# Reordering the opening of a hybrid decoder step: in-projection in halves, skip diagonals loaded, pooled sums and evictions moved

## The edit

In block 0 the first four column tiles of the in-projection are computed over all of k before the other four; their evictions, the send of `u` and its return move ahead of other work. The skip diagonals `H8` are built on the host and loaded by GpSimd's queue, behind the send of `u`, and VectorE no longer computes them. The ring, the transposes of block 1 and ScalarE's list follow the new order: block 1's in-projection is cut in two around `within_chunks(0)`, and `gelu_y(0)` stands ahead of the evictions of block 1's `v`. On VectorE the sum into `KB` stands ahead of `pool_sums(0)`. The second half of `w_out` is loaded after block 0's gate input has landed, the first half ahead of two reciprocal roots.

```diff
     turns_in(0, range(4, 8))
+    turns_tr1(1, (0, 1))
     turn(("k",), s_kd, 1, 2)
-    turns_tr1(1, range(4))
+    turns_tr1(1, (2, 3))
...
-        for n in range(4, 12):
+        for n in range(4, 8):
             x1_load(n)
         u_out(0)
         u_in(0)
+        for n in range(8, 12):
+            x1_load(n)
...
-                e.wait_ge(s_h8, 2)
+                e.wait_ge(s_h8, 16)
...
-            for m in range(8):
-                o = bank(m) if m < 4 else rb(("i", 0, m))
-                ins = e.matmul(o, lhsT=w_in[:, k, m * 128:(m + 1) * 128], rhs=hT[:, k, :], start=(k == 0), stop=(k == 7))
+            for m in range(4):
+                ins = e.matmul(bank(m), lhsT=w_in[:, k, m * 128:(m + 1) * 128], rhs=hT[:, k, :], start=(k == 0), stop=(k == 7))
                 if k == 7:
                     ins.then_inc(s_i)
+        for m in range(4, 8):
+            for k in range(8):
+                ins = e.matmul(rb(("i", 0, m)), lhsT=w_in[:, k, m * 128:(m + 1) * 128], rhs=hT[:, k, :], start=(k == 0), stop=(k == 7))
+            ins.then_inc(s_i)
...
         for c in range(4):
+            if c == 2:
+                norm1_tr(1, 0)
+                norm1_tr(1, 1)
...
-        norm1_tr(1, 0)
-        norm1_tr(1, 1)
         chunk_states(0)
         norm1_tr(1, 2)
         norm1_tr(1, 3)
-        in_proj(1, range(8))
+        in_proj(1, range(4))
         within_chunks(0)
+        in_proj(1, range(4, 8))
+        from_states(0)
         norm1_tr(2, 0)
         norm1_tr(2, 1)
-        from_states(0)
...
+        evac_in(0, range(4))
         for n in range(4, 8):
             square1(n)
...
-        evac_in(0, range(8))
         normed1(4)
-        for c in range(4):
-            if c == 2:
-                normed1(5)
+        normed1(5)
+
+        def evac_b8(c):
             e.wait_ge(s_gtr, c + 1)
             e.activation(out=B8[:, 4 * c:4 * c + 4, :, :, :].rearrange("p q r a n -> p (q r) a n"),
                          in_=bank(2 * (c % 2), 2).rearrange("p (a x n) -> p x a n", a=2, n=64), func=AF.Copy).then_inc(s_bst)
+
+        evac_in(0, range(4, 8))
+        evac_b8(0)
+        evac_b8(1)
+        evac_tr1(1, 0)
+        evac_tr1(1, 1)
+        evac_b8(2)
+        evac_b8(3)
+        normed1(6)
+        normed1(7)
         e.wait_ge(s_kmm, 1)
...
-        evac_tr1(1, 0)
-        normed1(6)
-        evac_tr1(1, 1)
-        normed1(7)
         evac_tr1(1, 2)
         evac_tr1(1, 3)
         for n in range(8, 12):
             square1(n)
-        e.wait_ge(s_t8, 16 * T8)
-        e.activation(out=T8m[:, 0::2], in_=T8s[:, :, 0::2, :].rearrange("p j g h -> p g j h"), func=AF.Copy).then_inc(s_t8a)
         evac_in(1, range(4))
         normed1(8)
         normed1(9)
+        e.wait_ge(s_t8, 16 * T8)
+        e.activation(out=T8m[:, 0::2], in_=T8s[:, :, 0::2, :].rearrange("p j g h -> p g j h"), func=AF.Copy).then_inc(s_t8a)
+        gelu_y(0)
         evac_in(1, range(4, 8))
         evac_tr1(2, 0)
         normed1(10)
         evac_tr1(2, 1)
         normed1(11)
-        gelu_y(0)
         evac_tr1(2, 2)
         evac_tr1(2, 3)
         evac_pool(0)
...
-        e.wait_ge(s_idb, 16)
-        skip_diagonals(0, 8)
-
...
-        skip_diagonals(8, 24)
...
-        e.wait_ge(s_zero, 5)
-        pool_sums(0)
-
         e.wait_ge(s_kmm, 1)
         e.wait_ge(s_dkl, 2)
...
-        e.wait_ge(s_v, o.n[s_v])
+        e.wait_ge(s_zero, 5)
+        pool_sums(0)
         pool_less(0)
...
+        e.wait_ge(s_um, 128)
+        e.dma_start(out=H8[:], in_=h8_d).then_inc(s_h8, 16)
         e.dma_start(out=pool_w[:], in_=k3(pool_w_d)).then_inc(s_poolw, 16)
         e.dma_start(out=w_glu[:], in_=k3(w_glu_d)).then_inc(s_wglu, 16)
...
+        e.wait_ge(s_kmm, 1)
+        e.dma_start(out=w_out[:, 0:4, :], in_=k3(w_out_d)[:, 0:4, :]).then_inc(s_wout, 16)
         for n in range(8, 12, 2):
             inv1(n, 2)
-        e.wait_ge(s_kmm, 1)
-        e.dma_start(out=w_out[:, 0:4, :], in_=k3(w_out_d)[:, 0:4, :]).then_inc(s_wout, 16)
...
         halo(1)
+        inv1(SAMP1)
         e.wait_ge(s_t8m, 1)
         e.wait_ge(s_t8a, 1)
+        e.wait_ge(s_ygu, 16)
         e.dma_start(out=w_out[:, 4:8, :], in_=k3(w_out_d)[:, 4:8, :]).then_inc(s_wout, 16)
-        inv1(SAMP1)
```

More of the change, by code:

```diff
@@ L32 @@
 TL = NS + 4
-V_G1, V_PS, V_DS, V_CW, V_CB, V_IC, V_IO, V_HP, V_IE, V_D8, V_G2 = 0, 8, 12, 16, 148, 192, 256, 320, 321, 338, 370
-NV = 378
+V_G1, V_PS, V_DS, V_CW, V_CB, V_IC, V_IO, V_HP, V_IE, V_G2 = 0, 8, 12, 16, 148, 192, 256, 320, 321, 338
+NV = 346
 SP_ARE, SP_AIM, SP_LDT, SP_BRE, SP_BIM, SP_CRE, SP_CIM = 0, 16, 32, 48, 304, 560, 816
@@ L69, in build_program @@
     s5p_d = din("s5p", [128, NSP])
+    h8_d = din("h8", [128, 8, 4, 128])
     h0_d = din("h0", [128, 2, NQ, NS])
@@ L1236, in _ @@
         TS(out=ps2, in0=V(V_PS, 4), scalar1=2.0, scalar2=None, op0=ALU.mult).then_inc(o.up(s_ps2))
-        def skip_diagonals(c0, n):
-            TT(out=H8[:].rearrange("p x k m -> p (x k) m")[:, c0:c0 + n], in0=identb[:].unsqueeze(1).broadcast_to([128, n, 128]),
-               in1=V(V_D8 + c0, n).unsqueeze(2).broadcast_to([128, n, 128]), op=ALU.mult).then_inc(o.up(s_h8))
-        e.wait_ge(s_idb, 16)
-        skip_diagonals(0, 8)
         e.wait_ge(s_sin, 2)
@@ L1694, in _pack_inputs @@
     vecs[:, V_G2:V_G2 + 8] = A(inp["norm_ffn_g"])[0].reshape(8, 128).T
-    vecs[:, V_D8:V_D8 + 32] = np.tile(skip.transpose(2, 1, 0).reshape(16, 32), (8, 1))
+    h8 = np.zeros((8, 16, 8, 4, 8, 16), f32)
+    for j in range(8):
+        for h in range(16):
+            h8[j, h, :, :, j, h] = skip[:, :, h].T
     dk = np.zeros((32, 4, 4, 2, 16), f32)
@@ L1716, in _pack_inputs @@
         "vecs": vecs, "g3b": row(inp["norm_final_g"]),
-        "dk": dk.reshape(32, 512), "ident": np.eye(128, dtype=f32), "s5p": s5p,
+        "dk": dk.reshape(32, 512), "ident": np.eye(128, dtype=f32), "s5p": s5p, "h8": h8.reshape(128, 8, 4, 128),
     }
```

## The program it belongs to

```python
h = _rmsnorm(x, norm_mix_g)
proj = h @ w_in                                  # (l, 1024) @ (1024, 1024)
u, v = proj[..., :D_S5], proj[..., D_S5:]
y_s5, new_re, new_im = _s5_mixer(u, ...)         # complex diagonal scan, Re(C h) + D u, GELU, GLU
y_pool, new_pool = _pool_mixer(v, ...)           # windows 2/4/8/16: mean minus token, per-group map
x = x + jnp.concatenate([y_s5, y_pool], axis=-1) @ w_out
h = _rmsnorm(x, norm_ffn_g)
y_ffn, new_conv = _conv_ffn(h, conv_buf, ffn_w_up, ffn_conv_w, ffn_conv_b, ffn_w_down)
x = x + y_ffn
...
y = jnp.real(jnp.einsum('ghp,nlgp->nlgh', c, h)) + d_skip * uf
y = jax.nn.gelu(y.reshape(n, l, D_S5), approximate=False)
y = y * jax.nn.sigmoid(y @ w_glu)
```

## Baseline

| what | value |
|---|---|
| median of 3 runs | 739.34 us (737.84 to 740.01) |
| the profiled execution's own time | 742.19 us |
| its span on the slowest core | 741.2 us (cores 729.2 to 741.2) |
| TensorE matmul busy | 658.4 us, 89% of the span |
| VectorE busy | 475.4 us, 64% |
| ScalarE busy | 404.3 us, 55% |
| GpSimd busy | 184.8 us, 25% |
| TensorE busy, 46.4 to 62.1 us | 4.47 of 15.7 us, granted clock 0.68 |
| TensorE busy, 82.8 to 101.2 us | 5.83 of 18.4 us, granted clock 0.68 |

### One profiled run, no edit

One profiled execution on the slowest core, in us unless ns is written; L12 is line 12 of the kernel. 1 busy time (PEld: TensorE's weight loads), 2 busy tenths in 40 slices (PEclk: granted clock), 3 DMA queues, 4 the chain that ended last, 5 costly groups with the idle time before them and its releaser, 6 DMA issues.

```text
span 741.2 us, 12299 instructions; the slowest of 8 cores (729.2 to 741.2 us)
## 1 busy us (share of the span) xinstructions
PE 658.4 (89%) x4464; PEld 319.9 (43%) x4464; DVE 475.4 (64%) x459; ACT 404.3 (55%) x613; POOL 184.8 (25%) x181
## 2 busy tenths in 40 slices
PE   0666758989788898999999999999999999999995
PEld 0334525445444344444444444444444444444442
DVE  6998849679883664587777677777777642243222
ACT  5987475664839645776776766667664211111111
POOL 2542310100311121534434343232332210000000
PEclk9997969999999899999999999999999999999999
DMA  8956745392795330764454342221200633234311
GB/s 238 337 98 188 134 130 183 114 256 64 188 254 181 128 143 30 163 146 118 100 122 121 85 114 76 68 86 58 86 0 1 203 117 114 89 114 146 112 59 57
DMA packets 38410, 92.99 MB, mean 125 GB/s; under 512 B 5456, under 2 KB 15552, under 8 KB 38320
## 3 DMA queue, kind: packets, MB, share of 16 engines
q1 hardware_dynamic: 32064, 80.52, 34.6%
q0 software_dynamic: 6288, 11.70, 9.1%
HBM read 78.60 MB, written 22.96 MB: 137 GB/s over the span
## 4 chain that ended last, share of the span: by engine, by line
PE 80%; DMA 9%; ACT 3%; issue 3%; SPq 3%; DVE 1%; POOL 0%; ACTq 0%; DVEq 0%; POOLq 0%
PE ps L821 42%; PE ps L867 21%; PE ps L666 5%; PE ps L593 5%; DMA um<-sb_uJ 3%; DMA sb_x<-x 2%; PE ps L683 2%; PE ps L654 2%; DMA sb_stg<-w_in 2%; SPq L405 1%; DMA x<-sb_x 1%; ACT sb_h L987 1%; ACT sb_hT L899 1%; PE ps L572 1%; PE ps L608 1%
## 5 line engine op out<-in xcount | busy, mean ns | idle before, releaser
L821 PE MATMUL ps<-sb_h,sb_w_up 128*128 128x512 bf16 x1408 | 315.8, 379 | 3.4 <-ACT sb_h L987 3.4
L1372 DVE SCALAR_TENSOR_TENSOR sb_cvt<-ps,sb_vecs,sb_cvt 128x1023 f32<-128x1023 f32 (+1 forms) x88 | 112.8, 1282 | 93.4 <-ACT sb_cvt L1153 93.4
L821 PEld LDWEIGHTS ps<-sb_h,sb_w_up 128*128 128x128 bf16 x1408 | 112.7, 97 | 129.4 <-issue 5.2
L1153 ACT ACTIVATE sb_cvt<-ps,sb_vecs 128x1024 f32<-128x1024 f32 (+1 forms) x88 | 105.5, 1201 | 100.1 <-PE ps L823 57.1
L1655 POOL TENSOR_TENSOR sb_actT<-sb_cvt 128x1024 bf16<-128x1024 f32 (+1 forms) x44 | 103.6, 2355 | 204.1 <-DVE sb_cvt L1374 194.8
L867 PE MATMUL ps<-sb_w_dn,sb_actT 128*128 128x512 bf16 x704 | 152.3, 379 | 0.0
L1374 DVE SCALAR_TENSOR_TENSOR sb_cvt<-ps,sb_vecs,sb_cvt 128x1022 f32<-128x1022 f32 x88 | 112.8, 1282 | 9.2
L867 PEld LDWEIGHTS ps<-sb_w_dn,sb_actT 128*128 128x128 bf16 x704 | 68.8, 98 | 83.1 <-issue 0.4
L1568 POOL TENSOR_SCALAR sb_stae<-sb_stat 128x1 f32<-128x1 f32 (+2 forms) x43 | 16.3, 379 | 307.3 <-ACT sb_yo L1195 136.0
L1195 ACT ACTIVATE sb_yo<-sb_xd 128x1024 f32<-128x1024 f32 (+1 forms) x17 | 18.0, 1057 | 122.9 <-DVE sb_xd L1554 122.9
L976 ACT ACTIVATE sb_w_up<-sb_wsd,sb_vecs 128x256 bf16<-128x256 f32 x152 | 64.2, 498 | 0.0
(11 more groups left out here) (227 smaller groups left out, 599.9 us busy)
## 6 DMA issues: line engine op xcount, KB each, us to landing
sb_wsd<-w_up SPq DMA_DIRECT2D x38, 512.0 KB, 3.8
sb_x<-x SPq DMA_DIRECT2D x22, 512.0 KB, 7.9
x<-sb_x SPq DMA_DIRECT2D x16, 512.0 KB, 4.9
sb_xd<-x SPq DMA_DIRECT2D x16, 512.0 KB, 4.0
y<-sb_yo SPq DMA_DIRECT2D x16, 512.0 KB, 2.9
sb_w_dn<-w_down POOLq DMA_DIRECT2D x22, 256.0 KB, 4.4
sb_stg<-w_in SPq DMA_DIRECT2D x8, 512.0 KB, 13.9
sb_x1b<-x SPq DMA_DIRECT2D x6, 512.0 KB, 8.6
```

The lines of the kernel that those rows point to most:

```text
L821: ins = e.matmul(o[:, i * 512:(i + 1) * 512], lhsT=w, rhs=h2[2 * u + i][:, k, 0:512], start=(k == 0), stop=(k == 7))
L1153: e.activation(out=cvt[:, n % 2, gv, 0:1024 - c0], in_=bank(2 * pair(h), 2)[:, c0:1024], func=AF.Identity, scale=cw(ch, 2), bias=cb(ch)).t ...
L1372: STT(out=c1, in0=p1, scalar=cw(ch, 1), in1=c1, op0=ALU.mult, op1=ALU.add).then_inc(o.up(s_v))
```

## On the chip

Run time went up by 1.1%.

The changed kernel took 747.19 us (median of 4 runs, 744.91 to 750.08) against 739.25 us: a ratio of 1.011 (95% interval 1.008 to 1.0141). It is 7.9 us slower. The profiled span is 746.8 us on its slowest core (cores 740.2 to 746.8); before, the cores took 729.2 to 741.2. The granted clock is about the same (0.961 to 0.970, before 0.964 to 0.972).

A forecast was written before the change was run, and what follows sets the result against it. Up to about 130 us chains between engines, not TensorE, were taken to bound the kernel. Block 1's transposed evictions ending near 97 instead of 101.06 saved 4 us: 739.3 - 4 = 735.3 us, 8 in 10 between 730.5 and 739.5.

The forecast's parts named there:

- Block 0's transfer lands some 9 us earlier: Block 0's in-projection: four column tiles finish near 38.2, half of 16.43 us, so its scan inputs' transfer lands 9 us earlier.
- VectorE reaches the states near 62.5, 1.8 us gained: Block 0's scan: B complete near 56.6, pooled sums after the K product near 55; states reached at 62.5, not 64.30.
- The product with the carried states comes near 84.5: End of block 0 on TensorE: the state product, at 86.28 before, was to run near 84.5.
- Block 1's transfer lands before the table load at about 85.5: Block 1's transfer starts 5 us earlier, half the output weights later; 9.6 us from product to table load become about 1.
- The GELU and about 8 us of ScalarE work behind it: ScalarE, end of block 0: GELU 3.2 us, then ten operations, about 8 us, ending near 97 instead of 101.06.
- The way to the other side: Diagonals in the software queue push weights into the gather and block 1's transfer: ten us lost, evictions near 104, 742 us.

## Review

### Why the prediction was wrong

The prediction was 735.3 us, faster by 4 us; the kernel took 747.2 us, slower by 7.9.

The main cause of the measured outcome is the new order at the end of block 0, which makes ScalarE and TensorE do in sequence behind one wait what they did before during another. With the old order put back alone the kernel took 739.1 us (ratio 1.0001, interval 0.998 to 1.0022): the whole loss. In a kernel that computed the diagonals on VectorE and loaded the first half of the output weights behind block 1's send, the same step back gave 730.1 us instead of 739.6. So the order cost 8.1 us with the change's loads and 9.5 with the software queue nearly clear. The loads lengthen the wait, and under the new order that costs too: with the skip diagonals alone computed on VectorE again the ratio fell from 1.011 to 1.0018 (0.9991 to 1.0044). With all of the change's weight loads put back it was 1.0066 (1.0041 to 1.0091, 744.0 us); there half of the output weights ran beside the matrices' reads and the rest beside block 1's send.

By the traces the order costs twice. From the GELU's table load 12.2 to 12.3 us pass until block 1's states in each of the four kernels measured with the new order, whatever their loads, and 5.8 to 5.9 us in each of the four with the old: 6.4 us. Ahead of it, the second half of block 1's projection (7.65 us) stands on TensorE behind the product that waits for the Toeplitz matrices; with it back in front the table load came at 93.72 instead of 97.97, another 4.3 us, though the matrices were only 0.8 us earlier. Where the software queue was nearly clear and the matrices early, that second part was 1.6 us (table load at 86.37 instead of 87.96). Over the eight kernels measured, the time less the place of block 1's states stays between 637.0 and 639.6 us, while that place moves by 18 us, so what is lost ahead of the states is lost in the end.

Step by step:

- Block 0's transfer lands some 9 us earlier: right in size, in part by luck. It was fetched back at 48.82 instead of 58.46 us. But half of the in-projection took 9.72 us, not 8.2, and ended at 40.13, not 38.2, which is 6.3 us earlier than the whole did. The rest came from the send: 6.9 us passed from its first issue to the fetch, 11.4 before, when the pooling and gate weights were issued just ahead of it. Whether these made the difference was not tried.
- VectorE reaches the states near 62.5, 1.8 us gained: it was 65.12, 0.8 us later than the 64.30 of before. B was complete at 58.77, not 56.6, but VectorE came later than that. The K product began at 55.68 as said and took 1.0 us; the sum into `KB` followed it at 56.88, and the pooled sums, 7.3 us long, ran from 57.68 to 65.02.
- The product with the carried states comes near 84.5: this is the step that failed. VectorE's last state was there at 83.66 + 1.23 = 84.89 us, but the product ran at 97.24. The sum took the scan as its only wait and put what stands ahead of it on TensorE at nothing. It now stands behind the product with the matrices and behind the second half of block 1's projection; the matrices came at 84.11 (in the kernel before they were there when ScalarE was free for them, at 71.11), that product took until 89.8, the projection 7.65 us. 12.7 us against the forecast, where the sum had 4 us of gain.
- Block 1's transfer lands before the table load at about 85.5: it landed at 90.45, 5.4 us earlier than before, not 10 or more. Its eight issues began at 76.55 and took 9.6 us, on the queue that had waited for the matrices' round trip. The gap from the product to the table load did shrink, from 9.6 to 0.7 us (1 forecast), but only because the product was later still. With the product on time the GELU would have waited for the transfer, and the evictions would have ended near 90.45 + 11.6 = 102 us (an estimate from these rows): no gain.
- The GELU and about 8 us of ScalarE work behind it: right in size. From the table load to the end of the last eviction 109.56 - 97.97 = 11.6 us were measured, 11.2 forecast. The ten operations took 8.4 us, since four of them, the evictions of `v`, are about half as long as the 1.0 us that was put down for one. It was a cost that the sum meant to pay out of a GELU 10 us earlier, and the GELU came 2 us later.
- The way to the other side was named: the diagonals and the weights behind them push into the gather, the matrices' way through memory and back. That happened (the write of the matrices took 8.06 us, before 2.9, the last read back 10.44). With the diagonals alone computed on VectorE again the matrices were copied at 76.5 us and the ratio fell from 1.011 to 1.0018. But the forecast had the evictions end at 104 and the time at 742 us in that case. Its own numbers, 97 and ten microseconds lost, give 107 and 745. The evictions ended at 109.6, since the projection behind the product was left out here too.

The transfers of both kinds of queue shared the engines: in the stretch of the slow write the software queue took 76% of the engines' time and moved 0.99 MB, beside 0.76 MB of the other queue. The Trainium skill, "DMA: Bandwidth & Descriptors", section "Issuing engines are not separate DMA queues", says that transfers issued from the Sync, Scalar and GpSimd engines run on the same 16 DMA engines and interleave; the trace agrees, 8.06 us against 2.9 us for the same 128 KB. The later token loads are in that stretch too; but with the diagonals gone the write still took 7.80 us, where from 60 to 66 us the software queue held the engines' whole time (100.6%) and the other queue 7.5%.

What there was to win stood on another stall, ScalarE's 8.10 us wait for block 1's send beside the output weights. Moving these weights alone, in the kernel before, behind that send (and the second half behind the gate's input) gave 732.7 us (0.9897, interval 0.9866 to 0.9928). The change moved the second half back but the first half ahead, into the gather. How the order's cost divides between the projection's place and the evictions' place, each by a run of its own, was not tried; the 4.3 and 6.4 us are read from the traces of runs in which both moved.

### What to carry to other kernels

When an in-order engine's program is rearranged, price every item for the latest of all its waits and of everything that now stands ahead of it: an item whose own input is ready (here at 84.9 us) starts when the slowest wait in front of it ends (here 97.2). Work that was done in another wait's shadow is not free to move: behind the wait it costs its full length, here 6.4 us more in each of four kernels. A load that replaces idle-engine arithmetic takes transfer time from small round trips that others wait for, and the first thing to try against such a stall is to move the bulk loads, alone, out of the way.

### What the runs showed of the hardware

A 128 KB write landed in 2.9 us where GpSimd's software queue moved nothing. Beside that queue full of diagonals and weights it took 8.06 us, and 7.6 in the other kernel with the same loads. It took 7.80 us when the 1 MB of diagonals was gone but the pooling, gate and output weights were there. In three kernels with only the pooling and gate weights in the queue it took 3.0, 4.8 and 5.3 us, where the queue held 20, 65 and 49% of the engines' time from 60 to 66 us. So the diagonals did not slow this write much; without them the last read issued took 4.5 us instead of 10.4. Each of these is one trace.

The timelines also show VectorE beside GpSimd (the first two lines are of the kernel before, the other four of the changed one):

```profile
77.62 3.18 DVE L1205 SCALAR_TENSOR_TENSOR sb_tD<-sb_tA,sb_tabs 128x1024 f32<-128x1024 f32 x1
77.64 1.90 POOL L1620 COPY sb_T8m<-sb_T8s 128x2048 bf16<-128x2048 bf16 x1
...
78.44 1.22 DVE L1220 SCALAR_TENSOR_TENSOR sb_tD<-sb_tA,sb_tabs 128x1024 f32<-128x1024 f32 x1
83.66 1.23 DVE L1220 SCALAR_TENSOR_TENSOR sb_Hb<-sb_tC,sb_tD 128x1024 bf16<-128x1024 f32 x1
84.15 2.49 POOL L1627 COPY sb_T8m<-sb_T8s 128x2048 bf16<-128x2048 bf16 x1 [11.31 <-DMA sb_T8s<-kd]
84.80 1.87 DVE L1447 TENSOR_TENSOR sb_HL<-sb_tC,sb_tD 128x16 f32<-128x16 f32 x1
```

In the kernel before, one VectorE operation of two float32 inputs took 3.18 us at 77.62 while GpSimd copied its half of the matrices (77.64, 1.90 us); its like took 1.22 us. In the changed kernel the copy runs at 84.15, behind the scan's products, the same operation takes 1.22 us, and the scan ends at 84.89 instead of 86.03 although it began 0.8 us later: a gain of 2 us that the prediction didn't see, and that came to nothing, as the product it feeds waited until 97.24. There the copy meets a small VectorE operation instead, which takes 1.87 us (0.18 before) and ends with the copy, at 86.7. The Trainium skill, "SBUF — State Buffer", section "SBUF: two separate sides", says that a VectorE operation with two SBUF inputs and a GpSimd operation that reads SBUF lock the shared port pair for a whole instruction, so that the later one waits; the trace agrees, 1.96 us longer beside a copy of 1.90 us and 1.69 us longer in the changed kernel. In the kernel before, the two starts lie 0.02 us apart, so this trace doesn't say which came first.
